# Order of score blocks on TensorE in two self-attentions: two units one behind the other

**Profiler page.** How to read it: one execution, slowest core, us unless ns; L and a number is a source line. 1 busy time by engine, 2 the same in 40 slices (tenths; PEclk the granted TensorE clock), 3 DMA queues, 4 the chain that set the end, 5 groups by cost and what they waited for, 6 DMA issues and landing times.

```text
span 2345.1 us, 39463 instructions
## 1 busy us (share of the span) xinstructions
PE 2253.8 (96%) x15808; PEld 1665.8 (71%) x15808; DVE 1196.8 (51%) x1686; ACT 688.4 (29%) x1247; POOL 1213.3 (52%) x682
## 2 busy tenths in 40 slices
PE   6999999999999999999888998999999999999999
PEld 2446777788888754448885665667888777888887
DVE  7985854655530345664345435666225546555500
ACT  3125112434320224433333314772001232333200
POOL 0017987388887400000004435557878547877786
PEclk9999999999999999999999999999999999999999
DMA  8451533322222222120001232001224212332222
GB/s 324 150 203 37 217 142 108 112 99 92 95 99 98 83 88 72 63 75 4 5 4 38 90 131 68 2 2 63 99 91 140 80 56 81 99 98 94 94 99 98
DMA packets 62685, 216.50 MB, mean 92 GB/s; under 512 B 6866, under 2 KB 9051, under 8 KB 62547
## 3 DMA queue, kind: packets, MB, share of 16 engines
q1 hardware_dynamic: 50448, 179.81, 22.6%
q10 hardware_dynamic: 7906, 20.62, 2.4%
q0 software_dynamic: 4192, 14.06, 1.8%
HBM read 210.99 MB, written 9.76 MB: 94 GB/s over the span
## 4 chain that ended last, share of the span: by engine, by line
PE 75%; POOL 11%; issue 6%; DVE 6%; DMA 1%; ACT 1%; POOLq 0%; SPq 0%; ACTq 0%; DVEq 0%
PE banks L479 13%; PE banks L480 13%; PE banks L481 13%; PE banks L396 13%; POOL WH L432 5%; POOL WL_A L435 4%; PE banks L1809 3%; PE banks L1764 3%; PE banks L639 2%; PE banks L655 2%; PE banks L692 2%; PE banks L1405 1%; PE banks L821 1%; POOL BIG L778 1%; PE banks L521 1%
## 5 line engine op out<-in xcount | busy, mean ns | idle before, releaser
L432 POOL TENSOR_TENSOR WH<-W,ZERO 128x1024 fp32r<-128x1024 f32 x218 | 422.0, 1936 | 346.1 <-PE banks L481 279.3
L435 POOL TENSOR_TENSOR WL_A<-W,WH 128x1024 fp32r<-128x1024 f32 x162 | 407.9, 2518 | 12.8
L396 PE MATMUL banks<-H,W 128*128 128x512 f32 x688 | 301.4, 596 | 2.3 <-DVE H L584 1.2
L479 PE MATMUL banks<-HF,WH 128*128 128x512 f32 x704 | 275.9, 392 | 1.3 <-DVE HF L2692 1.3
L481 PE MATMUL banks<-HF,WL_A 128*128 128x512 f32 x704 | 273.9, 389 | 0.0
L480 PE MATMUL banks<-HF,WH 128*128 128x512 f32 x704 | 273.9, 389 | 0.0
L396 PEld LDWEIGHTS banks<-H,W 128*128 128x128 f32 x688 | 130.3, 191 | 170.0 <-issue 161.7
L469 POOL TENSOR_TENSOR WH<-W,ZERO 128x1024 fp32r<-128x1024 f32 x20 | 40.8, 2038 | 285.8 <-DVEq L380 204.4
L480 PE MATMUL banks<-HR,WH 128*128 128x512 f32 x416 | 166.4, 400 | 0.0
L479 PEld LDWEIGHTS banks<-HF,WH 128*128 128x128 f32 x704 | 132.2, 188 | 29.4 <-DVE HF L2692 1.7
L480 PEld LDWEIGHTS banks<-HF,WH 128*128 128x128 f32 x704 | 132.2, 188 | 27.7 <-issue 0.2
(11 more groups left out here) (444 smaller groups left out, 4628.9 us busy)
## 6 DMA issues: line engine op xcount, KB each, us to landing
W<-stream SPq DMA_DIRECT2D x312, 512.0 KB, 3.5
BIG<-stream ACTq DMA_DIRECT2D x30, 512.0 KB, 6.5
BIG<-stream SPq DMA_DIRECT2D x20, 512.0 KB, 6.7
bias_rows<-bias_lines POOLq DMA_DIRECT2D x1, 4096.0 KB, 20.8
BIG<-bias_rows POOLq DMA_DIRECT2D x1, 2816.0 KB, 14.1
X<-x_t SPq DMA_DIRECT2D x2, 1024.0 KB, 7.5
bias_rows<-bias_lines POOLq DMA_DIRECT2D x1, 2048.0 KB, 15.6
BIG<-bias_rows POOLq DMA_DIRECT2D x1, 2048.0 KB, 10.6
```

The source lines that it names most:

```text
L396: last = nc.tensor.matmul(bank, W[:, slot, (lo + k) * P:(lo + k + 1) * P], r, start=(k == 0), stop=(k == len(rhs) - 1))
L432: nc.gpsimd.tensor_tensor(WH[:, half, :], W[:, slot, :], ZERO[:, 0:1].to_broadcast([P, D]), ALU.add)\
L435: nc.gpsimd.tensor_tensor(WL[stage][half], W[:, slot, :], WH[:, half, :], ALU.subtract)\
L479: nc.tensor.matmul(out_ap, w_hi, hi, start=start, stop=False)
```

**Timings so far.**

| what | before |
|---|---|
| median of 3 runs | 2343.55 us (2342.52 to 2345.12) |
| profiled execution, time / span | 2346.85 / 2345.1 us |
| granted TensorE clock, mean | 0.992 |
| busy share PE / PEld | 96% / 71% |
| busy share DVE / ACT / POOL | 51% / 29% / 52% |
| share of the chain that ended last: PE, POOL, DVE | 75%, 11%, 6% |
| of it L639 (scores) / L655 (turns) / L692 (sums) | 2% / 2% / 2% |

**Reference program.**

```python
scores = jnp.einsum('bcqhd,bckhd->bhcqk', qc, kb) * (HEAD_DIM ** -0.5) + bias
probs = jax.nn.softmax(jnp.where(valid, scores, NEG_INF), axis=-1)
out = jnp.einsum('bhcqk,bckhd->bcqhd', probs, vb)
...
s_s = einsum('bqghd,bgqkd->bgqhk', qb, k_g) * scale + group_bias(rel_table, t5_bucket(dist_s))
o_s = einsum('bgqhk,bgqkd->bqghd', masked_softmax(s_s, dist_s >= 0), v_g)
...
s_w = einsum('bqghd,bkgd->bgqhk', qb, kw_b) * scale + group_bias(rel_table, t5_bucket(dist_w))
o_w = einsum('bgqhk,bkgd->bqghd', masked_softmax(s_w, m_w), vw_b)
out = gb[..., 0:1] * o_c + gb[..., 1:2] * o_s + gb[..., 2:3] * o_w
```

**Modification.** In each loop of two units, TensorE makes the scores of both before it turns and sums anything; each unit is then turned and summed in its own step as before. The waits, the banks, and the other engines' programs stay as they are.

```diff
+            def scores(i):
+                u = units[i]
+                for c in range(2):
+                    if i >= 2:
+                        pe.wait_ge(p_max, 2 * (a0 + i - 2) + c + 1)
+                    elif blocks is not None:
+                        pe.wait_ge((b_act, b_dve)[i], 2)
+                    for part in u["parts"]:
+                        last = nc.tensor.matmul(psum[2 * (i % 2) + c][:, part["at"]], part["q"][c], part["k"][c],
+                                                start=True, stop=True)
+                    last.then_inc(p_sc, 1)
             for i in range(n + SUM):
-                if i < n:
-                    u = units[i]
-                    for c in range(2):
...
-                        last.then_inc(p_sc, 1)
+                if i % 2 == 0:
+                    for two in range(i, min(i + 2, n)):
+                        scores(two)
                 if i == 1 and first is not None:
                     first(pe)
                 if i == TURN:
```

More of the change, by code:

```diff
@@ L629, in pe_pairs @@
             a0, n = BASE[stage].pair, len(units)
-            for i in range(n + SUM):
-                if i < n:
-                    u = units[i]
-                    for c in range(2):
[L634 to L640, removed]
-                        last.then_inc(p_sc, 1)
+            def scores(i):
[9 more added lines that the diff above has]
+                    last.then_inc(p_sc, 1)
+            for i in range(n + SUM):
+                if i % 2 == 0:
+                    for two in range(i, min(i + 2, n)):
+                        scores(two)
                 if i == 1 and first is not None:
```

**Forecast.** TensorE was taken to set the pace of the second self-attention and GpSimd the end of the first. The forecast was 2343.55 - 4.6 + 0.3 = 2339.3 us, range 2336.5 to 2343.5.

**Outcome.** About level: a run takes 0.25% less time than it did.

| what | before | after |
|---|---|---|
| median, 15 runs each | 2345.63 us (2339.86 to 2352.22) | 2339.06 us (2333.08 to 2344.71) |
| ratio, 95% interval | | 0.9975 [0.9964, 0.9985] |
| span of the profiled execution | 2345.1 us | 2339.2 us |
| second self-attention, first score to first matmul of the next stage | 152.91 us | 147.56 us |
| score blocks in it (number) | 47.21 us (45) | 43.71 us (23) |

The kernel is faster by 0.25%: 5.9 us, with an interval of 3.5 to 8.4. The lengths of blocks are sums of differences of consecutive starts on TensorE, less the waits. In the changed kernel scores are L638, turns L660, sums L697 and the block sums L677, L682 and L688 (L639, L655, L692 and L672, L677 and L683 before).

What follows compares the result with a forecast made beforehand.

Steps and rivals of the forecast that it cites:

- The term for the score blocks: Second self-attention on TensorE: 22 pairs each pay the 0.21 us price of changing matmul kind once, saving 4.6 us.
- refilling the pipeline: Where scores now precede a turn and a sum, refilling may cost 0.3 us.
- No gain from the first self-attention: First self-attention: GpSimd's normalising sets the end; its 12 units would save under 1 us, counted as zero.
- The rival: Second self-attention: second unit's scores 0.4 us late in 22 pairs, 8.8 us lost, about 2347.8 us; chance slower by >0.2% 0.12.

**Why the prediction was right in its time, and where its steps missed.**

- **Time and direction.** 2339.3 us was forecast and 2339.06 us measured. That the two lie so close is in part luck: the kernel before measured 2345.63 us in the longer series and 2343.55 in the three runs that the forecast started from, and two terms of the sum were off in opposite directions. The forecast gain was 4.3 us; the measured ratio of 0.9975 makes it 5.9 us [3.5, 8.4]. That is faster by over 0.2%, to which the forecast gave 0.41, less than the 0.47 for a change within 0.2%.
- **The main cause: a score block on TensorE pays up to 0.21 us that does not depend on its size, and 22 blocks fewer pay it.** TensorE makes scores, turns (transposes of the probabilities by the identity) and sums (their products with the values), one block of each for a unit, a pair of heads with up to 512 keys. Score blocks in the second self-attention fell from 47.21 us in 45 blocks to 43.71 us in 23. With the odd unit's scores as early, or nearly so, but a turn between the two blocks, they were at 47.15 us. With one small turn put between the two units of each later pair of the changed kernel they were at 47.19 us and the whole gain was lost (ratio 1.0007), 2.4 us of it to the turns' own work; with an extra score matmul in the same place, behind the same wait and of twice the work, the kernel stayed at 0.9986. So the price belongs to the change of the kind of matmul and not to the wait at a block's start, which every unit still has. The weight loads show where it is paid. In a pair of 512 keys of the changed kernel the odd unit's first weight load starts at 1508.50 us, together with the even unit's last matmuls, and its own matmuls follow 0.43 us later; the first and the last step of the pair take 0.53 us each, and the turn behind it starts its first weight load only with itself, at 1509.88 us. The kernel before holds a case of its own: where four turns of another line follow eight turns, the two blocks take 1467.11 - 1465.65 = 1.46 us, and apart 1.02 + 0.59 = 1.61. The Trainium skill, page "TensorEngine Tiling (Array Packing)", section "Key Properties", says that a change of the tiling mode, and not just of the tile, drains the engine. These traces agree: going from 64*128 to 128*128 and back costs 0.46 us with a turn of 0.107 us of work between, while an added matmul of 64*128 costs its work alone, 0.22 us.
- **The term for the score blocks, 22 x 0.21 = 4.6 us, was too large.** The pairs of 384 and of 512 keys save 0.21 us each, as forecast; the pair of the two joined units (2x128 and 2x256 keys) saves only 1.73 - 1.61 = 0.12. That makes 7 x 0.12 + 7 x 0.21 + 8 x 0.21 = 4.0 us at full clock. The trace's sum is 3.5, mostly because units 4 and 5, the first pair that the change brings together, ran partly at half the granted clock, and longer so: 3.21 us in one block against 3.07 in two. Where the joined units lose the rest, the trace shows: in the kernel before, the two heads' matmuls start 0.01 us apart to the end of such a unit (1502.81 and 1502.82 us), in the changed kernel 0.11 us apart (1498.96 and 1499.07), so the second head ends later by the missing 0.09 us. Why they fall out of step was not tested.
- **The forecast that refilling the pipeline would cost 0.3 us failed.** It gave time back: TensorE's waits in the stage fell from 8.03 to 6.66 us, mostly a turn's wait of 1.2 us for VectorE's copy. With only units 4 to 7 in pairs that wait went too, and with the odd unit's scores moved up behind the even unit's turn, so without any adjacency, the waits were at 6.68 us. So the stage's 152.91 - 147.56 = 5.35 us are 3.50 of score blocks, 1.37 of waits and 0.5 of the rest.
- **No gain from the first self-attention: right.** GpSimd's normalising runs without a gap at its end, 8.5 and 3.3 us before and after, and the last turn waits for it. With the new order there alone the ratio was 1.0003 [0.9994, 1.0012], with it in the second self-attention alone 0.9975 [0.9963, 0.9987]. The 2.8 us between the two profiles of that stage came from subtractions on VectorE ahead of it, which took 6.35 or 2.50 us, and the old order has been seen with either.
- **The rival, scores held up by VectorE's reading behind a later turn, did not happen.** No wait of that kind stands in the changed kernel's trace beyond the two at the stage's start, 3.3 us before and after: the turns and sums between, some 3 to 4 us, cover the chain, as the forecast read it.

What stays open: with the odd unit's scores moved up but parted from the even unit's by a turn, the kernel measured 0.9985 [0.9975, 0.9995], 3.5 us less than before, where its trace shows a stage shorter by 1.7 us. The interval holds 1.7, so the time alone does not tell how the whole gain is shared between adjacency and lead; the single traces do, with 3.5 us in the score blocks and 1.4 us in the waits.

**What to carry to other kernels.**

Where TensorE sets the pace and its blocks follow each other without a wait, read the true length of a block from the next start and compare blocks of two sizes: what is left at size zero was paid here at the changes of kind, about 0.2 us for a block of 1 us. Order blocks of the same kind next to each other where buffers allow it, count the changes, not the matmuls, and look at each shape by itself: the joined units gave back 0.12 us and not 0.21. In a stage that another engine bounds, as GpSimd did here, the same reordering gives nothing.

**What the runs showed of the hardware that I had not expected.**

- **One head's scores cost as much as two heads' scores.** 128 more keys for both heads cost 1.06 - 0.85 = 0.21 us, an extra 128 keys for one head alone 0.22 us. The heads lie on partitions 0 to 63 and 64 to 127 and run side by side: the matmuls of the two start 0.01 us apart in the trace. The Trainium skill, page "TensorEngine Tiling (Array Packing)", section "Key Properties", says that tiles work independently and can load weights and multiply in parallel; the two lengths agree with it.
- **A reordering also moves work under another clock.** After the waits at the stage's start, 1.23 and 2.03 us, the granted clock stood at 0.50 (1.2 GHz) for some us in every profile. The same two score blocks of 512 keys took 3.07 us before, 3.21 after and 4.00 with units 4 to 7 alone in pairs, by how much of them fell into that stretch. With the changed kernel's order in the second self-attention alone they took 4.00 us too, so one order differs by 0.8 us between executions. So lengths are compared from a stretch at a granted clock of 1.00.
